# Expert layer of a decoder trunk: one stream of 56 units, with token rows moved by indirect transfers through memory in place of one-hot products

**Profile.** How to read it: one execution, slowest core, us unless ns; L and a number is a source line. 1 busy time by engine, 2 the same in 40 slices (tenths; PEclk the granted TensorE clock), 3 DMA queues, 4 the chain that set the end, 5 groups by cost and what they waited for, 6 DMA issues and landing times.

```text
span 1814.8 us, 19233 instructions
## 1 busy us (share of the span) xinstructions
PE 1734.8 (96%) x7924; PEld 1335.9 (74%) x7924; DVE 1283.2 (71%) x1149; ACT 1005.3 (55%) x932; POOL 37.7 (2%) x68
## 2 busy tenths in 40 slices
PE   7989999999898999899999999999999999999996
PEld 5755557888786555678778788788788788787885
DVE  5544555544545544678888888888888888888885
ACT  3414434443434244367667677677677676676773
POOL 1110000000002000000000000000000000000000
PEclk9989999999899999899999999999999999999999
DMA  8525326553354341869999899899899899899990
GB/s 278 172 93 185 94 95 230 186 186 116 140 179 145 141 128 69 316 231 360 344 331 364 324 345 365 314 357 368 302 365 367 309 362 368 300 365 335 338 351 25
DMA packets 202599, 464.63 MB, mean 256 GB/s; under 512 B 6766, under 2 KB 20692, under 8 KB 202505
## 3 DMA queue, kind: packets, MB, share of 16 engines
q1 hardware_dynamic: 201348, 461.71, 70.8%
q10 hardware_dynamic: 1156, 1.61, 0.3%
HBM read 462.24 MB, written 1.06 MB: 255 GB/s over the span
## 4 chain that ended last, share of the span: by engine, by line
PE 85%; DVE 6%; issue 4%; ACT 3%; POOL 1%; DMA 1%; DVEq 0%; SPq 0%; ACTq 0%
PE ps L1898 56%; PE ps L1532 6%; PE ps L1560 5%; PE ps L1829 3%; PE ps L1567 2%; ACT w_hi L862 2%; PE ps L2003 2%; PE ps L1911 2%; PE ps L1847 1%; PE ps L1971 1%; PE ps L1667 1%; PE ps L1653 1%; PE ps L1700 1%; DVE hT L1331 1%; DMA arena<-in_w_in_dram 1%
## 5 line engine op out<-in xcount | busy, mean ns | idle before, releaser
L1349 DVE TENSOR_TENSOR w_lo<-arena,w_hi 128x2048 fp32r<-128x2048 f32 (+1 forms) x345 | 781.2, 2274 | 197.8 <-ACT w_hi L862 197.5
L862 ACT CAST w_hi<-arena 128x2048 fp32r<-128x2048 f32 (+1 forms) x345 | 654.0, 1896 | 257.2 <-PE ps L1898 257.1
L1898 PE MATMUL ps<-w_hi,e_hi 128*128 128x512 f32 x896 | 359.6, 401 | 1.5 <-DVE e_lo L1428 1.5
L1898 PE MATMUL ps<-w_hi,e_lo 128*128 128x512 f32 x896 | 351.1, 392 | 0.0
L1898 PE MATMUL ps<-w_lo,e_hi 128*128 128x512 f32 x896 | 241.4, 391 | 0.0
L1898 PEld LDWEIGHTS ps<-w_hi,e_hi 128*128 128x128 f32 x896 | 168.4, 188 | 38.1 <-issue 3.3
L1898 PEld LDWEIGHTS ps<-w_lo,e_hi 128*128 128x128 f32 x896 | 168.2, 188 | 37.4
L1898 PEld LDWEIGHTS ps<-w_hi,e_lo 128*128 128x128 f32 x896 | 168.4, 188 | 37.1 <-issue 1.7
L1898 PE MATMUL ps<-w_hi,a_hi 128*128 128x512 f32 x536 | 168.2, 395 | 3.9 <-DVE a_lo L1323 3.9
L1898 PE MATMUL ps<-w_hi,a_lo 128*128 128x512 f32 x536 | 166.7, 392 | 0.0
L1898 PE MATMUL ps<-w_lo,a_hi 128*128 128x512 f32 x536 | 142.9, 391 | 0.0
(11 more groups left out here) (316 smaller groups left out, 1901.5 us busy)
## 6 DMA issues: line engine op xcount, KB each, us to landing
arena<-in_moe_w_gate_dram SPq DMA_DIRECT2D x56, 2048.0 KB, 10.3
arena<-in_moe_w_up_dram SPq DMA_DIRECT2D x56, 2048.0 KB, 10.1
arena<-in_moe_w_down_dram SPq DMA_DIRECT2D x56, 2048.0 KB, 9.5
arena<-in_w_in_dram SPq DMA_DIRECT2D x20, 2048.0 KB, 9.5
arena<-in_dense_w_gate_dram SPq DMA_DIRECT2D x5, 2048.0 KB, 7.9
arena<-in_dense_w_up_dram SPq DMA_DIRECT2D x5, 2048.0 KB, 7.9
arena<-in_dense_w_down_dram SPq DMA_DIRECT2D x5, 2048.0 KB, 7.6
arena<-in_nsa_cmp_w_dram SPq DMA_DIRECT2D x4, 2048.0 KB, 8.4
```

The lines of the kernel that those rows point to most:

```text
L862: nc.scalar.copy(w_hi[q % SPLIT_BUFS][:, 0:w], src[:, w * half:w * half + w]).then_inc(hi_ready, 1)
L1349: V.tensor_tensor(w_lo[q % SPLIT_BUFS][:, 0:w], src[:, w * half:w * half + w], w_hi[q % SPLIT_BUFS][:, 0:w].bitcast(F32), ALU.subtract).th ...
L1898: ins = mm(out_, lhs, rhs, start=(opening and k == 0 and n == 0), stop=(closing and k == rows - 1 and n == len(which) - 1))
```

**Timings so far.**

| what | value |
|---|---|
| time, median of 3 runs | 1815.57 us (1814.43 to 1820.3) |
| the profiled execution | 1816.47 us, span 1814.8 us, granted clock 0.985 |
| TensorE busy (PE) | 1734.8 us, 96% |
| VectorE busy (DVE) | 1283.2 us, 71% |
| ScalarE busy (ACT) | 1005.3 us, 55% |
| GpSimd busy (POOL) | 37.7 us, 2% |
| DMA | 464.63 MB, mean 256 GB/s |
| expert weights in it | 3 x 56 loads of 2048.0 KB |

**Reference program.**

```python
D_MODEL, SEQ, N_EXPERTS, TOP_K, EXPERT_FF = 1024, 256, 8, 2, 3584

def swiglu(h, w_gate, w_up, w_down):
    return (jax.nn.silu(h @ w_gate) * (h @ w_up)) @ w_down

def moe_swiglu(h, w_router, w_gate, w_up, w_down):
    logits = (h @ w_router).astype(jnp.float32)
    top_val, top_idx = lax.top_k(logits, TOP_K)
    weights = jax.nn.softmax(top_val, axis=-1)
    combine = jnp.sum(jax.nn.one_hot(top_idx, N_EXPERTS, dtype=jnp.float32) * weights[..., None],
                      axis=-2).astype(h.dtype)
    y = jnp.zeros_like(h)
    for e in range(N_EXPERTS):
        y = y + combine[..., e:e + 1] * swiglu(h, w_gate[e], w_up[e], w_down[e])
    return y
# in the layer: x = x + moe_swiglu(rmsnorm(x, ffn_norm), ...)
```

**Patch.** The eight experts become one stream of 56 units, so that the last down chunk of an expert comes after the first gate chunk of the next, and `e_hi` and `e_lo` have two buffers each (the second in `xn`). The normed rows are stored to memory once. For experts 1 to 7 TensorE makes the token numbers of the slots by two products of `pick` with one column; GpSimd issues an indirect transfer that fetches these rows (4 KB each), and TensorE turns them to columns by eight transposes. The output `ye` of experts 0 to 6 is stored to memory; near the end four indirect transfers (256 tokens, two experts each) fetch the rows of each token, and VectorE adds them to `x`, weighted. Expert 0 still gathers by `pick`, and expert 7 still spreads by `putT`; the first row past the stored ones is zero and stands for the choices that are expert 7. The numbers after `_AT` are half-chunks counted from the start of an expert in the stream; the steps of a half-chunk are run behind it in each engine's program.

```diff
+LAST = N_EXPERTS - 1
+NO_ROW = LAST * P
+Y_CHUNK = len(STREAM_CHUNKS) - MOE_RING
+PICK_AT, ROWS_KNOWN_AT, INDEX_AT, INDEX_OUT_AT = 6, 8, 12, 16
+TURN_AT, GAIN_AT, HIGH_AT, LOW_AT, Y_AT = 28, 31, 33, 36, EXPERT_HALVES + 3
+assert Y_CHUNK % MOE_RING == 0
...
+        e_his = [e_hi, nc.alloc_sbuf_tensor_at("e_hi1", [P, KD, P], F32R, offset=xn_at)]
+        e_los = [e_lo, nc.alloc_sbuf_tensor_at("e_lo1", [P, KD, P], F32R, offset=xn_at + 4 * KD * P)]
...
+        token_row = xTf[:, 320:322].bitcast(U32)
+        expert_row = xTf[:, 322:326].bitcast(U32)
+        expert_row_f = xTf[:, 326:330]
+        token_no = xTf[:, 3080:3080 + NT]
+        y_rows = arena[:, slot_at[slot_order[0]]:slot_at[slot_order[0]] + 4 * D].rearrange("p (c n) -> p c n", c=4)
...
+        tokens_dram = nc.dram_tensor("normed_tokens", (SEQ, D), F32, kind="Internal").ap()
+        experts_dram = nc.dram_tensor("expert_outputs", (NO_ROW + 1, D), F32, kind="Internal").ap()
...
+            for n, (kind, unit) in enumerate(STREAM_CHUNKS):
+                if n >= MOE_RING:
+                    sp.wait_ge(lo_ready, DENSE_HALVES + 2 * (n - MOE_RING + 1))
+                elif n == 0:
+                    bank_written(sp, (DEPTH - 1, "y", NT - 1, 1, 2))
+                elif n == 2:
+                    sp.wait_ge(merged, 4 * DEPTH)
+                elif n == 4:
+                    sp.wait_ge(out_lo_ready, 4 * DEPTH)
+                e = unit // EXPERT_UNITS
+                expert_load(n, e, kind, unit % EXPERT_UNITS, slice(e, e + 1))
+                if n == MOE_RING - 1:
+                    sp.wait_ge(xn_ready, 2 * NT * DEPTH)
+                    sp.dma_start(tokens_dram.rearrange("(t p) d -> p t d", p=P), xn[:, :, :]).then_inc(tokens_stored, 16)
...
+            pool.wait_ge(bgate_ready, 1)
+            pool.dma_start(experts_dram[NO_ROW:NO_ROW + 1, :].rearrange("o (a n) -> (o a) n", a=2),
+                           bgate[64:66, :].bitcast(F32)).then_inc(y_stored, 16)
+            pool.wait_ge(tokens_stored, 16)
+            for it in range(1, N_EXPERTS):
+                pool.wait_ge(index_ready, it)
+                pool.wait_ge(e_lo_ready, 2 * it)
+                pool.indirect_dma_start(rows_in, None, tokens_dram, bass.IndirectOffsetOnAxis(token_row[:, it % 2:it % 2 + 1], 0)
+                                        ).then_inc(rows_landed, 16)
+                pool.wait_ge(ye_ready, it + 1)
+                pool.wait_ge(ye_copied, it)
+                pool.dma_start(experts_dram[P * (it - 1):P * it, :], ye).then_inc(y_stored, 16)
+            pool.wait_ge(y_stored, 16 * N_EXPERTS)
+            pool.wait_ge(rows_known, 1)
+            pool.wait_ge(lo_ready, DENSE_HALVES + 2 * (Y_CHUNK + 1))
+            for c in range(4):
+                pool.indirect_dma_start(y_rows[:, c, :], None, experts_dram,
+                                        bass.IndirectOffsetOnAxis(expert_row[:, c:c + 1], 0)).then_inc(y_landed, 16)
 
...
+            def ye_out(it):
+                act_e.wait_ge(half_done, (it + 1) * EXPERT_HALVES + DENSE_HALVES + 2 * (it < LAST))
+                act_e.wait_ge(y_stored, 16 * (it + 1))
+                nc.scalar.copy(ye[:, 0:512], ps[:, 4, :]).then_inc(ye_ready, 1)
+
+            steps = {LAST * EXPERT_HALVES + 6: [lambda: put_out(1)]}
+            for it in range(LAST):
+                q = it * EXPERT_HALVES
+                for h in range(2):
+                    steps[q + HIGH_AT + 2 * h] = [lambda it=it, h=h: gathered_rounded(it + 1, (it + 1) % 2, (h,))]
+                steps[q + Y_AT] = [lambda it=it: ye_out(it)]
+            ffn_rounded_parts(STREAM_CHUNKS, DENSE_HALVES, NT * len(DENSE_GROUPS), (0,), [512] * (N_EXPERTS * EXPERT_UNITS),
+                              lambda eng, m: expert_landed(eng, 0, m), expert_slot, lambda t: 2, lambda t: 0, extra=steps)
+            ye_out(LAST)
...
+            def index_out(it):
+
+                dve.wait_ge(index_done, it)
+                V.tensor_copy(token_row[:, it % 2:it % 2 + 1], ps[:, 1, 300:301]).then_inc(index_ready, 1)
+
+            def rows_of_tokens():
+
+                row, inside, chosen = (route[:, n] for n in (9, 10, 11))
+                slot0 = slots[:, :, 0:8]
+                link(V.scalar_tensor_tensor(out=row, in0=experts_row, scalar=float(P), in1=slot0, op0=ALU.mult, op1=ALU.add))
+                link(V.tensor_scalar(inside, slot0, P - 0.5, None, ALU.is_lt))
+                link(V.scalar_tensor_tensor(out=row, in0=row, scalar=-float(NO_ROW), in1=inside, op0=ALU.add, op1=ALU.mult))
+                for c, oh in enumerate((oh0, oh1)):
+                    link(V.tensor_tensor(chosen, oh, row, ALU.mult))
+                    link(V.tensor_reduce(expert_row_f[:, NT * c:NT * c + NT], chosen[:, :, 0:LAST], AX.X, ALU.add))
+                link(V.tensor_scalar(expert_row_f, expert_row_f, float(NO_ROW), None, ALU.add))
+                V.tensor_copy(expert_row, expert_row_f).then_inc(rows_known, 1)
+
+            def add_experts():
+
+                dve.wait_ge(y_landed, 4 * 16)
+                for c in range(2):
+                    for t in range(NT):
+                        ins = V.scalar_tensor_tensor(out=x[:, t, :], in0=y_rows[:, NT * c + t, :], scalar=w_top[:, t, 3 + c:4 + c],
+                                                     in1=x[:, t, :], op0=ALU.mult, op1=ALU.add)
+                    link(ins)
+                dve.sem_inc(combined, 1)
 
             pick_tokens(0, True)
...
+            def ye_out(it):
+                dve.wait_ge(half_done, (it + 1) * EXPERT_HALVES + DENSE_HALVES + 2 * (it < LAST))
+                dve.wait_ge(y_stored, 16 * (it + 1))
+                V.tensor_copy(ye[:, 512:1024], ps[:, 5, :]).then_inc(ye_copied, 1)
+
+            steps = {ROWS_KNOWN_AT: [rows_of_tokens]}
+            for it in range(LAST):
+                q = it * EXPERT_HALVES
+                steps[q + PICK_AT] = [lambda it=it: pick_tokens(it + 1, indexed=True)]
+                steps[q + INDEX_OUT_AT] = [lambda it=it: index_out(it + 1)]
+                for h in range(2):
+                    steps[q + GAIN_AT + 2 * h] = [lambda it=it, h=h: gathered_scaled(it + 1, h)]
+                    steps[q + LOW_AT + h] = [lambda it=it, h=h: gathered_remainder(it + 1, h, (it + 1) % 2)]
+                steps[q + Y_AT] = [lambda it=it: ye_out(it)]
+            ffn_remainders(STREAM_CHUNKS, DENSE_HALVES, NT * len(DENSE_GROUPS), (0,), [512] * (N_EXPERTS * EXPERT_UNITS),
+                           expert_slot, lambda t: 3, lambda t: 0, extra=steps)
+            add_experts()
+            ye_out(LAST)
...
+            def index_tokens(it):
+
+                pe.wait_ge(pick_ready, it + 1)
+                for t in range(NT):
+                    ins = mm(ps[:, 1, 300:301], pick[:, t, :], token_no[:, t:t + 1], start=(t == 0), stop=(t == NT - 1))
+                ins.then_inc(index_done, 1)
+
+            def turn_rows(it, h):
+
+                pe.wait_ge(rows_landed, 16 * it)
+                pe.wait_ge(gains_applied, 2 * it - 1 + h)
+                for j in range(4):
+                    ins = turn(ps[:, 6 + h, P * j:P * j + P], rows_in[:, P * (4 * h + j):P * (4 * h + j + 1)], ident[:, :])
+                ins.then_inc(gathered, 1)
...
+            def y_free(it):
+                if it == 0:
+                    pe.wait_ge(added, 1)
+                else:
+                    pe.wait_ge(ye_ready, it + 1)
+                    pe.wait_ge(ye_copied, it)
+
+            steps = {LAST * EXPERT_HALVES + 3: [lambda: turn_put(LAST)]}
+            for it in range(LAST):
+                q = it * EXPERT_HALVES
+                steps[q + INDEX_AT] = [lambda it=it: index_tokens(it + 1)]
+                for h in range(2):
+                    steps[q + TURN_AT + 2 * h] = [lambda it=it, h=h: turn_rows(it + 1, h)]
+            ffn(STREAM_CHUNKS, DENSE_HALVES, NT * len(DENSE_GROUPS), (0,), [512] * (N_EXPERTS * EXPERT_UNITS), EXPERT_UNITS,
+                lambda k, t, e: e_his[e % 2][:, k, :], lambda k, t, e: e_los[e % 2][:, k, :],
+                lambda t: 2, lambda t: 3, lambda t: 0, lambda t: 4, y_free=y_free, extra=steps,
+                inputs_split=lambda t, e, half: pe.wait_ge(e_lo_ready, 2 * e + half + 1))
+            spread_out(1)
```

In the chunks' loops `u` now runs over 56 units; `u % span` marks the first and last down chunk of an expert, and the former two-step hook became `extra`, a table of steps by half-chunk:

```diff
-                    first = half == 0 and (kind != "down" or u == 0)
-                    last = half == 1 and (kind != "down" or u == len(widths) - 1)
+                    first = half == 0 and (kind != "down" or u % span == 0)
+                    last = half == 1 and (kind != "down" or u % span == span - 1)
...
-                        if extra and m == 1 and half == 1:
-                            extra()
+                        for step in extra.get(2 * m + half, ()):
+                            step()
...
-            for it in range(N_EXPERTS):
-                expert(it // PAIR, it % PAIR, last=(it == N_EXPERTS - 1))
```

(116 more changed lines are left out.)

38 lines of the change are left out of this document (28 added, 10 removed).

**Estimate beforehand.** TensorE was taken to bound the kernel: 9.4 us leaves each boundary and 1.2 plus 0.4 come, net 7.8, about 7.1 with small waits; seven times gives 50 us, so 1815.6 - 50 = 1766 us, range 1755 to 1782.

**Outcome.** The edit saved 2.9% of the run time.

The changed kernel takes 1763.59 us (median of 4 runs, 1761.97 to 1764.0) against 1815.86 us of the kernel before, measured beside it: ratio 0.9705, 95% interval 0.9693 to 0.9717. The forecast was 1766 us.

The account below looks back on a forecast made before the run.

Parts of the forecast that it names:

- The bound: Expert layer: TensorE is the limit, busy 40 of 40 us while the loads move 368 GB/s.
- The split: Each expert boundary: 9.4 us leaves TensorE, as products, a wait for the copy of ye, and idle and issue time.
- the products: Leaving TensorE at each boundary: gather product 3.9 us, turn of the put matrix 0.4, spread product 3.67.
- the wait for the copy of `ye`: Ahead of the spread product at each boundary: 0.59 us of TensorE waiting goes.
- the order of the chunks: Before the last down product: about 0.9 us idle and issue time goes, covered by the next expert's gate product.
- what comes in: TensorE, each boundary: eight turns of fetched rows, 1.2 us, and two one-column index products, 0.4 us by estimate.
- the terms: Each of seven boundaries: 9.4 us leaves TensorE, 1.2 and 0.4 us come, net 7.8 us.
- new small waits: At each boundary: they lower the net 7.8 us a little, to about 7.1.
- The second limit: Weight and row loads: 371 GB/s needed per expert; if 364 is the ceiling, loads trail and the end nears 1775 us.
- The way to slower: Boundaries: GpSimd's indirect transfers come late behind the 2 MB loads, TensorE waits for rows, about 1825 us; slower 0.03.
- the feared 8: TensorE's wait for late rows in the slower case: more than 8 us at each boundary, about 1825 us.

**Why the time was forecast rightly, and what its sum had wrong.**

The forecast was 1766 us, by 7.1 us less at each of seven boundaries between experts; measured were 1763.6 us. From the first expert product to the end of the last down product the gain was 50.0 us, or 52.8 us without the 2.9 us by which the last expert's final 24 down products became slower: 7.5 us per boundary.

**The bound was right.** TensorE bounds the expert layer on both sides of the change: busy 40.0 of 40 us within an expert before, 119.75 of 120 us after, boundary included. Sixteen products of the gather's shape put back cost 24.5 us (3.5 us per expert), four of the spread's shape 18.9 us (2.7 us per expert). The forecast had 3.9 and 3.7 us, the busy time of the rows; with products that overlap their successors the distance between starts is the price (3.04 us for the four, where their row says 3.6).

**The split was wrong, though its sum held.** The forecast gave the products 8.0 us a boundary, the wait for the copy of `ye` 0.6 us and the order of the chunks 0.9 us, the idle and issue time before the last down product. With the order alone put back, and every row still moved by a transfer, the kernel took 1809.1 us, ratio 0.9951 to the kernel before: so of the gain of 53.6 us (by the ratio 0.9705, of the 1818.7 us of the kernel before beside these runs) the transfers with the old order bring only 9 us, and the new order on top of them 44.7 us. The order with the products kept is worth about as little: with both kinds put back at their measured prices the ratio would be 0.9705 + 0.0135 + 0.0104 = 0.9944, some 10 us of gain (an estimate from two runs, each with one kind; the new order with both kinds kept was not run). The main cause of the measured gain is thus the two together, some 35 of the 53.6 us by this estimate: taking the products away opens waits, and the stream's order lays the next expert's gate product over them.

**Why the sum held all the same.** It added up what stood on TensorE at an old boundary, and the new order leaves nearly nothing in its place. In the kernel before 14.2 us pass from the first gather product (1021.71 us) to the first product of the next expert (1035.93 us); of this the stream keeps the turn (TensorE's transpose of the last hidden values) and the 24 down products, 0.4 and 5.6 us. That saves 8.2 us a boundary, where the forecast's terms for it make 9.1: the products were priced by busy time, and 0.9 us of idle and issue time stood for 0.4 us idle in the trace. But what comes in was priced by busy time as well, 1.6 us for the turns and index products, and holds TensorE back for less (four such turns are busy 0.60 us and delay the next product by 0.4). The two errors nearly cancel: from one expert to the next the distance fell from 128.3 us (1035.93 to 1164.20) to 120.6 us (1036.80 to 1157.42), 7.7 us less, where the terms added up to 7.8. The 0.7 us then taken off for new small waits was not needed, since TensorE idles 0.25 us per expert in the stream and idled 0.23 us inside an expert before. So some 7.5 us a boundary came in the mean where 7.1 were forecast, and the 2.9 us lost at the end, which the forecast did not have, bring the total back to its 50 us. That last agreement is luck.

**Where the missing part was hidden.** At an expert's end TensorE must wait for the last hidden values, 2.2 us for VectorE's product of gate and up and 1.4 to 1.5 us for the remainder of its turned copy. The kernel before had put its two gather halves there, 1.95 us busy each, so its trace showed 0.4 us idle at the first and none at the second. The gather was hardly a cost in that place: with it left out of the kernel before, 27 us less work on TensorE, the time rose by 8 us (ratio 1.0045, interval 1.0028 to 1.0061). The wait's size could be read before the change, at the one expert's end without a gather, the last: there TensorE has the turn alone between the last up product and the last down product, and idles 2.15 us ahead of it and 1.40 us behind it.

**Why leaving out work made it slower.** TensorE's granted clock. Behind a boundary filled with gather products it stayed at 1.00, the level of 2.4 GHz; with the products left out and 3.6 us of idle time around one short turn, the following 5 us had a mean of 0.67, partly at the 1.2 GHz level, and with the order undone 0.70. The time up to the last down product is set by the chain through VectorE and ScalarE and is the same with and without the gather (5.1 and 5.0 us), so the products' 27 us buy nothing; the 24 down products behind then take 7.4 us in place of 5.8, at seven boundaries some 11 us. Summed over the experts, undoing the order in the changed kernel cost 27.3 us of idle time and 13.1 us of slower products, 40.4 of the 41.7 us between the profiled spans. The Trainium skill, page "TensorE: Matmul & The Clock Gate", section "Loop structure matters more than you think", says that whether products stay at the full clock is decided by the loop nest; these runs agree, with 0.67 and 0.70 against 1.00. In both kernels the clock fell behind each of the seven open boundaries, and in the kernel before behind none. At the last expert, where every kernel has the pause of 2.15 and 1.40 us, it fell in the traces of the changed kernel and of all six others made for the experiments (24 products in 7.2 to 8.65 us), and in the kernel before alone it stayed at 1.00 (5.78 us). What decides it there stays open.

**The second limit was further off than feared.** The forecast set a case in which the loads stop at 364 GB/s and the end comes at 1775 us. The changed kernel moved 375 GB/s (weights, rows and stores) with no wait for a weight chunk in its expert layer. With 3.7 MB more stored per expert the queues moved 398 GB/s, and the kernel became 8 us slower, with 29.8 us of ScalarE's waits for weights and 7.9 us more of TensorE's waits. That is the ceiling seen here for this mix of loads and stores: at the changed kernel's pace it would need some 404 GB/s (48.8 MB in 120.7 us, an estimate), and the rate stayed at 397 to 398. The page "Perfetto Trace Analysis" of the Trainium skill, section "Roofline", puts the bound of a single active core at its 16 DMA engines, about 435 GB/s; the highest rate over 120 us seen here is 398.

**The way to slower was real, and the lead closes it.** Rows that come late do stop TensorE. They land 7.2 us after GpSimd's issue, in the changed kernel well ahead of their turn. With the issue moved twelve half-chunks (34 us) later the kernel took 1802.7 us, 37 us more than the changed kernel: 28 us of waits for the rows, and a slower clock behind them (0.91 in the mean of 20 us around one). With 4.0 us a boundary in place of the feared 8 it would still have been faster than before (ratio 0.991).

**What to carry to other kernels.**

Before a product is priced by its busy time, look at what TensorE would be waiting for in its place: work that fills a forced wait costs nothing until the wait is gone, and taking it out alone can lose time through the clock, as the 8 us here. Read the bare wait from a place of the same code where the filler is missing, such as the last pass of a loop. Where work is taken away at a boundary, change the order across the boundary in the same step.

**What the runs showed of the hardware.**

- A row transfer by GpSimd (128 rows of 4 KB) landed in 7.2 us (median of 7), and was issued in 0.97 us, while 2 MB loads filled the queues; these (the gate chunks) landed in 10.3 us with and without the row transfers.
- Loads and stores together held 398 GB/s on one core, at a DMA share of 1.04; the 2 MB loads then took 19.6 to 22.1 us to land (medians), and the ring of six slots hid it but for 8 us of the whole time.
